# SwiGLU weights in another transfer order, and half of a down product moved ahead

### What is the reference?

```python
def _swiglu(h, w_in, w_out):
    gt, up = jnp.split(h @ w_in, 2, axis=-1)
    return (jax.nn.silu(gt) * up) @ w_out

for i in range(DEPTH):                       # DEPTH = 2, D_FF = 2816
    mods = (c_act @ ada_w[i] + ada_b[i]).reshape(B, 3, 3, D_MODEL)
    h = _modulate(x, norm_g[i, 0], mods[:, 0, 0], mods[:, 0, 1])
    x = x + MACARON_W * mods[:, 0, 2][:, None, :] * _swiglu(h, ffn_w_in[i, 0], ffn_w_out[i, 0])
    ...                                      # the mixer of the layer
    h = _modulate(x, norm_g[i, 2], mods[:, 2, 0], mods[:, 2, 1])
    x = x + MACARON_W * mods[:, 2, 2][:, None, :] * _swiglu(h, ffn_w_in[i, 1], ffn_w_out[i, 1])
```

### What was edited?

In a step of the queue, the down rows were issued after the modulation pieces of that step, one group ahead of the weight blocks of the next. Now a step issues its weight blocks, then the down rows that used to go just ahead of them, then its pieces; the last of the down rows follow the loop. All rooms and all counts that are waited for stay the same. In the first group, the first half of the down product of group 0 stands between the two products that gather in bank 0, and no longer after them.

```diff
                     blocks(n, g)
+                    if g > 2:
+                        down(t0 + g - 2)
                     pieces(n, g)
-                    down(t0 + g - 1)
                     if g in between:
                         load(between.index(g))
+                down(t0 + LAST - 1)
                 sp.wait_ge(sem("products"), 7 * (g0 + LAST - 1))
...
                         product(g, 0, "b11", a11, first=True)
+                        down_half(0, 0)
                         pe.wait_ge(sem("quad_acts"), 5 * (g0 + g) - 4)
                         product(g, 0, "b21", a12)
-                        down_half(0, 0)
                         pe.wait_ge(sem("sums"), g0 + g)
```

### What did one profiled run look like?

One profiled execution on the slowest core, in us unless ns is written; L12 is line 12 of the kernel. 1 busy time (PEld: TensorE's weight loads), 2 busy tenths in 40 slices (PEclk: granted clock), 3 DMA queues, 4 the chain that ended last, 5 costly groups with the idle time before them and its releaser, 6 DMA issues.

```text
span 2580.9 us, 37106 instructions
## 1 busy us (share of the span) xinstructions
PE 2188.9 (85%) x16596; PEld 1562.0 (61%) x16607; DVE 1082.5 (42%) x2010; ACT 339.9 (13%) x719; POOL 17.5 (1%) x21
## 2 busy tenths in 40 slices
PE   7999989999999999999999999976666666666666
PEld 6989768998989789889897878721111111111111
DVE  7766547776787565544454339410000000000000
ACT  2001331001000332211012211300000000000000
POOL 2000000000000000000000000000000000000000
PEclk9999999999999999999999999998877877777888
DMA  9877217786678240053342212799999999999998
GB/s 374 325 320 294 98 66 277 307 327 242 251 300 321 104 154 21 4 193 150 139 173 98 81 66 98 320 427 427 427 428 427 428 427 428 427 427 427 428 428 346
DMA packets 70863, 710.17 MB, mean 275 GB/s; under 512 B 7856, under 2 KB 7984, under 8 KB 9520
## 3 DMA queue, kind: packets, MB, share of 16 engines
q1 hardware_dynamic: 70704, 707.79, 66.9%
HBM read 706.71 MB, written 1.05 MB: 274 GB/s over the span
## 4 chain that ended last, share of the span: by engine, by line
PE 52%; DMA 29%; DVE 11%; issue 3%; ACT 2%; another core or an unknown queue 2%; SPq 1%; DVEq 0%; ACTq 0%
PE ps L841 14%; DMA arena<-in_experts 13%; PE ps L829 8%; DMA hT_sq<-in_experts 6%; PE ps L902 6%; PE ps L1038 4%; PE ps L1251 4%; DMA arena<-in_ffn_blocks 4%; DMA xT<-in_experts 4%; PE ps L1483 3%; PE ps L1519 2%; DMA ring<-in_experts 2%; DVE hT_sq L2052 2%; PE ps L1249 1%
## 5 line engine op out<-in xcount | busy, mean ns | idle before, releaser
L1483 PE MATMUL ps<-arena 128*32 128x512 f32 x1104 | 173.0, 761 | 99.9 <-DMA arena<-in_experts 99.4
L841 PE MATMUL ps<-xT,arena 128*128 128x128 f32 x1856 | 226.0, 278 | 17.5 <-DVE arena L2120 17.5
L1569 ACT ACTIVATE arena<-ps 128x256 f32<-128x256 f32 (+7 forms) x216 | 114.5, 538 | 949.3 <-PE ps L1497 311.0
L841 PEld LDWEIGHTS ps<-xT,arena 128*128 128x128 f32 x1856 | 217.4, 194 | 20.3 <-DVE arena L2120 20.2
L2052 DVE CUSTOM_DVE_ANT_0 hT_sq<-arena 128x1024 f32<-128x1024 f32 x192 | 227.1, 1221 | 1.2
L841 PE MATMUL ps<-hT_sq,arena 128*128 128x128 f32 x1392 | 169.8, 275 | 1.4 <-ACT arena L1569 1.2
L1483 PEld LDWEIGHTS ps<-arena 128*32 128x32 f32 x1104 | 34.1, 125 | 224.7 <-DMA arena<-in_experts 153.3
L841 PEld LDWEIGHTS ps<-hT_sq,arena 128*128 128x128 f32 x1392 | 166.4, 192 | 4.9 <-ACT arena L1569 1.4
L829 PE MATMUL ps<-hid,arena 128*128 128x256 f32 x704 | 159.4, 380 | 0.0
L829 PE MATMUL ps<-arena 128*128 128x256 f32 x640 | 145.3, 380 | 0.0
L829 PEld LDWEIGHTS ps<-hid,arena 128*128 128x128 f32 x704 | 130.7, 190 | 19.5 <-issue 1.9
(11 more groups left out here) (441 smaller groups left out, 2886.6 us busy)
## 6 DMA issues: line engine op xcount, KB each, us to landing
arena<-in_experts SPq DMA_DIRECT2D x106, 2048.0 KB, 50.1
arena<-in_ada SPq DMA_DIRECT2D x96, 1024.0 KB, 10.5
ring<-in_experts SPq DMA_DIRECT2D x34, 2048.0 KB, 49.9
arena<-in_ffn_blocks SPq DMA_DIRECT2D x66, 1024.0 KB, 9.5
ring<-in_ring_w SPq DMA_DIRECT2D x51, 1024.0 KB, 4.9
arena<-in_ffn_down SPq DMA_DIRECT2D x42, 1024.0 KB, 6.7
con<-in_experts SPq DMA_DIRECT2D x17, 2048.0 KB, 50.2
hT_sq<-in_experts SPq DMA_DIRECT2D x17, 2048.0 KB, 50.1
```

Source lines behind the costliest of these rows:

```text
L841: last = mm(f_bank(bank)[:, gu, :], w[:, gu, k4, :], right[:, k4, :], start=first and gu == 0 and k4 == 0, stop=True, skip_group_check=True)
L1483: last = mm(ps[32 * n:32 * n + 32, part, :], e_xe[:, kt, :], w[:, (kt % 2) * SLOT + n * 512:(kt % 2) * SLOT + (n + 1) * 512], start=kt == ...
L1569: return f(dst, src, ACT.Copy)
```

### How long did it take before?

| what | before |
|---|---|
| median of 3 runs | 2582.44 us |
| profiled execution | 2582.67 us, span 2580.9 us |
| TensorE matmul busy | 2188.9 us (85%) |
| VectorE busy | 1082.5 us (42%) |
| ScalarE busy | 339.9 us (13%) |
| mean granted TensorE clock | 0.93 |
| the four SwiGLU stages | from about 35 to 256, 425 to 645, 645 to 860 and 1110 to 1350 us |

### Faster or slower?

Slower: a run takes 0.69% more time than it did.

The changed kernel takes 2600.69 us (median of 4 runs, 2596.89 to 2603.00) against 2582.36 us: a ratio of 1.0069 with a 95% interval of 1.0052 to 1.0087, 18 us slower. The profiled execution is the fastest of the four, 2596.89 us with a span of 2595.1 us, so the trace shows 14.2 us of the loss.

A forecast was written before the change was run, and what follows sets the result against it. TensorE was taken to bound the kernel in the four SwiGLU stages, idling only where data come late. Terms 26 - 13.5 - 3.5 gave 9 us slower: 2591 us, between 2568 and 2611.

The forecast's parts named there:

- The down rows would come too late: Group starting near 103 us: issued last, down rows land at about 112.8, some 1.1 us after TensorE wants them.
- Twenty-four waits of about 1.1 us, 26 us: Eight groups in each of the three stages with modulation pieces: TensorE waits for down rows, costing 26 us.
- The queue would start earlier by the 3.28 us that VectorE no longer idles: Same group: VectorE's modulation work, which releases the last piece, ends 3.28 us sooner; down rows land about 112.8, not 116.1.
- About 4 us of the sums' waits would stay: Whole kernel: of TensorE's 17.5 us waiting for sums of weight blocks, about 4 stay, as first groups aren't touched.
- About 3.5 of the copy's 3.9 us would go: First two products of a stage: the moved half saves about 3.5 of 3.9 us waiting for ScalarE's copy.
- Nothing lost in the fourth stage: Fourth SwiGLU stage: no pieces there, blocks go out as soon as their room is free, so nothing is lost.
- The other side: Stages: down rows still land in time, only savings up to 17 us remain, about 2566 us; no chance of its own.

### Why the prediction came out right, and what it missed

**The cause.** The new order puts 2 MB of weight blocks ahead of down rows that TensorE needs first, and in three steps of the first stage also a 1 MB transfer for the mixer, which used to go out behind them. There is one room for down rows, so they can't be issued before the last down product has ended, and the next reads them 8.7 us later; behind two blocks that have only just gone out, or behind the mixer's transfer, they land too late. In the changed kernel TensorE waits 30.9 us in 14 waits for them, and not once before: 14.6 us in six groups whose blocks went out less than 1 us before the rows, 11.0 us in the three steps with the mixer's transfer, and 5.3 us in five others. The waits for sums of weight blocks that the order was to shorten fell by 14.6 us, and the moved half of the down product took away 3.9 us of waits for ScalarE's copy. That leaves 13 us, and the trace shows the experts starting 14.1 us later. With the order alone the kernel took 2604.4 us, with the moved half alone 2578.9 us: the loss is the order's.

**The down rows would come too late: right.** The prediction worked this out from one group: need 8.7 us after issue, landing about 1.1 us after the need. The sign and the mechanism held. With only one block ahead of the rows the waits for them fell to 7.8 us and the kernel took 2574.4 us, less than before the change.

**Twenty-four waits of about 1.1 us, 26 us: near in sum, wrong in shape.** It was 14 waits with a mean of 2.2 us; that a count too high and a size too low nearly cancel is luck. The group that the figure came from lost almost nothing, its rows landing after 8.94 us; the group behind it, with the mixer's transfer ahead of its rows, lost 3.77 us, its rows landing after 12.63 us. The step that failed was to take one group as all of them: it left out the mixer's transfer, and it left out that one group's wait changes the next. A group that stalls lets VectorE finish its work on the modulation pieces, so the queue of the next is not held and its rows arrive in time; the wait comes back after that. The second stage, which has no mixer's transfer in its steps, shows it too: waits of 3.61, 1.56 and 0.86 us there have a group without a wait between them.

**The queue would start earlier by the 3.28 us that VectorE no longer idles: only partly.** The issue of the third modulation piece waits until VectorE frees a room, and everything behind it in program order waits along, weight blocks above all. Where that hold ended with the group, blocks and rows went out within a microsecond or three of each other. With the pieces cut to a quarter of their bytes 20.4 us of the waits stayed (2587.5 us), so the pieces' bytes alone don't explain them. With the third piece issued behind the next blocks and rows 3.2 us stayed, and the kernel took 2566.3 us, although both blocks were still ahead of the rows. In the second and third stages the waits went from 15.9 us to 2.4 us with one block less ahead, and to 1.8 us with the third piece later: there the loss takes both, the blocks ahead and the blocks held. The last of these runs moved a piece's bytes and its hold together. In the first stage it also moved the mixer's transfer, and no run moved that transfer alone, so how much of the 11.0 us in its three steps would go with it stays open.

The Trainium skill states, in "DMA: Bandwidth & Descriptors", section "Queues, rings and completion order", that on each DMA engine descriptors are consumed in the order of its ring. The landings fit it: the longest of the down rows in the first stage took 9.0 us before, 12.8 us in the changed kernel, with blocks and mixer's transfer ahead, and 9.3 us with the third piece later.

**About 4 us of the sums' waits would stay: right**, 2.9 and 1.0 us. **About 3.5 of the copy's 3.9 us would go: right** as a wait, 3.9 us; in time the moved half alone gave 2.4 us (0.3 to 4.9).

**Nothing lost in the fourth stage: nearly.** One wait of 1.5 us for down rows stands there.

**Not in the sum: TensorE's clock.** Behind three of the waits the granted clock fell for a while (to 0.50 in the stretches behind two of them, to 0.66 on average over 3 us behind the third): 16 matmuls took 5.12, 5.40 and 6.75 us where 3.72 us is usual behind a wait, 6.1 us more in all. Before there were two such groups, of 32 shorter matmuls, 5.46 and 5.47 us where 3.84 us is usual, 3.3 us more. With the order alone there were six, 10.4 us more in all, at the same 30.9 us of waits. That explains why a run with the same waits can be longer, and probably why the median is 4 us above the profiled run; the other runs have no trace, so this last point is argued and not shown. The mean granted clock of whole runs, 0.933 in the profiled one and 0.926 to 0.929 in the other three, points the same way, but it takes in the experts too. The forecast was a loss of 9 us. The rows' waits were 4.9 us longer than forecast (30.9 against 26), the clock cost 2.9 us more than before, and 0.9 us more was saved than forecast. That makes 15.9 us where the trace shows 14.2; this difference of 1.7 us stays open, as does what the other three runs took beyond the profiled one.

**The other side.** The prediction's best case was 2566 us, if the down rows still came in time since the queue ran ahead. The change didn't reach it. The kernel with the third piece behind the next rows did, at 2566.3 us.

### What carries over to other kernels?

Before swapping two transfers in one queue, write down for each when its room comes free, when it is needed, and what stands ahead of it: the one with the shorter time from room to need goes first, unless the other can be out of the way before. Look for the issue that holds the queue (here a low-priority piece waiting for VectorE) before reordering what is behind it. A delay read from one group of a loop isn't the delay of each, since a stall changes what the next group finds.

### What was not expected of the hardware?

An idle stretch of TensorE didn't always cost it the clock. Stretches behind two waits of the changed kernel, of 3.77 us before 138.09 and 3.93 us before 181.12 (stretch, its length, busy us of PE, PEld, DVE, ACT and POOL, granted clock, DMA share, GB/s):

```profile
138.00:141.00 3.00, 2.91 (x13) 2.58 (x14) 2.93 (x5) 0.00 (x0) 0.00 (x0) 1.00 0.88 366
...
181.00:184.00 3.00, 2.88 (x7) 2.35 (x8) 2.93 (x5) 0.00 (x0) 0.00 (x0) 0.50 0.94 388
184.00:187.00 3.00, 3.00 (x20) 2.74 (x19) 0.83 (x2) 0.00 (x0) 0.00 (x0) 1.00 0.33 82
```

The first stayed at full clock, 2.4 GHz; the second fell to 0.50, 1.2 GHz, and was back at 1.00 in the next stretch. A wait of 2.72 us at 720 us cost the clock too, one of 3.61 us at 452 us didn't; and with the order alone the first stage's wait of 3.82 us, nearly that of 3.77 us here, made the next 16 matmuls take 5.41 us and not 3.72.

The Trainium skill, "TensorE: Matmul & The Clock Gate", section "Part 1: The HAM clock gate (the "warmup" mystery)", lists these two levels for the clock gate. The stretches above show both. The Trainium skill also says there that the number of slowed matmuls at the start of a kernel varies from run to run of the same kernel. No kernel here has two traces, so no run here shows that; the nearest to it are the two kernels with almost the same wait, of which one slowed and the other didn't.
